# Score maps of a gated recurrence as 64x64 products, and a router that starts from unnormalised rows

## The edit

A map is made for two chunks of 64 tokens apart: distances 32 to 1 and the diagonal as two 64x64 products each, one for the upper and one for the lower half of the partitions, and distance 64 as one 64x64 product between the chunks. One bank holds a map, four banks serve in turn; VectorE multiplies and sums 448 columns instead of 1024 and copies two 64-column pieces into AT0. The state step takes the first 64 columns from AT with 64 rows and the second 64 from AT0 with 128 rows.

The router's weights are multiplied by the gain beforehand; logits come from xT, which is not normalised, and are multiplied by the reciprocal norm of each token (rstd turned to tokens) afterwards. The rows xn are no longer made: x is turned once, ScalarE writes it out twice (scaled for hm_dram, plain for xtok), and the gain is applied when an expert's gathered rows leave PSUM, now on VectorE. The tables of the first 32 blocks come straight from the rank within the expert; block numbers, overflow tables and the mixing weights stand behind them, the last two steps of them between the first and the second expert. The second load of gate and up weights waits for the logits instead of the norm.

```diff
-        AT = at_(13824, 16, P)
+        AT = at_(13824, 16, 64)
+        AT0 = at_(13824 + 1024, 16, 64)
...
-        def blocks(eng, body, first, end):
+        def blocks(eng, body, first, end, between=None):
 
 
             body(first // 2, 0, False, True)
+            if between:
+                between()
...
+            pool.wait_ge(MS["ti"], 2)
...
             act_e.wait_ge(MS["lgT"], 1)
-            nc.scalar.activation(lnb[0:36, :], PS[0:36, 0, :], ACT.Identity).then_inc(MS["lgs"], 1)
-            def weight_exps():
-                act_e.wait_ge(MS["rq"], 1)
-                nc.scalar.activation(rt[:, 0:16], rt[:, 0:16], ACT.Exp).then_inc(MS["rp"], 1)
-                act_e.wait_ge(MS["rq"], 2)
-                nc.scalar.activation(rt[:, 20:24], rt[:, 20:24], ACT.Exp).then_inc(MS["rp"], 1)
-
-            for g in range(16):
-                if g == 8:
-                    weight_exps()
+            nc.scalar.activation(sq2[0:36, 0, :], PS[0:36, 2, :], ACT.Identity).then_inc(MS["lgs"], 1)
+            act_e.wait_ge(sems["rc"], nth("rc", DEPTH, 41))
+            for g in range(8):
                 act_e.wait_ge(MS["tr"], g + 1)
-                qt, half = g % 8 // 2, g % 2
-                dst = (hmt[qt] if g < 8 else xtok[:, qt, :])[:, half * T:half * T + T]
-                nc.scalar.activation(dst, PS[:, 4 + g % 4, :], ACT.Identity).then_inc(MS["te"], 1)
-                if g < 8 and half:
+                qt, half = g // 2, slice(g % 2 * T, g % 2 * T + T)
+                nc.scalar.activation(hmt[qt][:, half], PS[:, 4 + g % 4, :], ACT.Identity, scale=rtok[:, qt:qt + 1])
+                nc.scalar.activation(xtok[:, qt, half], PS[:, 4 + g % 4, :], ACT.Identity).then_inc(MS["te"], 1)
+                if g % 2:
                     act_e.wait_ge(MS["te"], g + 1)
                     act_e.dma_start(hm_dram[qt * P:qt * P + P, :], hmt[qt]).then_inc(MS["hd"], 16)
...
-                    b = 2 + 2 * (i % 2)
-                    nc.vector.tensor_tensor(gtmp[:, :], PS[:, b:b + 2, :].rearrange("p a b -> p (a b)"),
-                                            gmask, ALU.mult).then_inc(v_ch, 1)
+                    b = 2 + i % 4
+                    nc.vector.tensor_tensor(gtmp[:, 0:GRAM], PS[:, b, 0:GRAM], gmask, ALU.mult).then_inc(v_ch, 1)
+                    nc.vector.tensor_copy(AT0[0:64, i, :], PS[0:64, b, GRAM:GRAM + 64])
                     v.wait_ge(v_ch, v_step())
-                    nc.vector.tensor_reduce(AT[:, i, :], gtmp[:, :].rearrange("p (l t) -> p t l", t=P),
-                                            AX.X, ALU.add).then_inc(sems["at"], 1)
+                    nc.vector.tensor_reduce(AT[:, i, :], gtmp[:, 0:GRAM].rearrange("p (l t) -> p t l", t=64),
+                                            AX.X, ALU.add).then_inc(v_ch, 1)
+                    v.wait_ge(v_ch, v_step())
+                    nc.vector.tensor_copy(AT0[64:P, i, :], AT[64:P, i, :]).then_inc(sems["at"], 1)
...
+            wge = par[:, M_WGE:M_WGE + 36 * KO].rearrange("p (c e) -> p c e", e=36)
+            nc.vector.tensor_tensor(wge, wge, gain8.unsqueeze(2).broadcast_to([P, KO, 36]), ALU.mult).then_inc(v_ch, 1)
...
+            nc.vector.tensor_copy(rtok, PS[:, 1, 160:160 + QT]).then_inc(sems["rc"], 1)
+            v.wait_ge(sems["rc"], nth("rc", DEPTH, 41))
             tt(lg[:, :, :], PS[:, 1, 0:144].rearrange("p (q e) -> p q e", e=36),
-                     over(par[:, M_BGE:M_BGE + 36], (QT, 36)), ALU.add).then_inc(v_ch, 1)
+               rtok.unsqueeze(2).broadcast_to([P, QT, 36]), ALU.mult).then_inc(v_ch, 1)
+            v.wait_ge(v_ch, v_step())
+            tt(lg[:, :, :], lg[:, :, :], over(par[:, M_BGE:M_BGE + 36], (QT, 36)), ALU.add).then_inc(v_ch, 1)
...
+            iota = par[:, M_IOTA:M_IOTA + P]
+            twice = oh12.unsqueeze(2).broadcast_to([P, 2 * QT, 2, NEXP])
+            ts(tok_at, twice, par[:, M_P:M_P + 1], None, ALU.mult)
+            tt(row_at, twice, par[:, M_ROW:M_ROW + 4 * QT].rearrange("p (j c) -> p j c", c=2).unsqueeze(3).broadcast_to(
+                [P, 2 * QT, 2, NEXP]), ALU.mult).then_inc(v_ch, 1)
+            v.wait_ge(v_ch, v_step())
             v.wait_ge(MS["rk"], 1)
-            ps_rank = PS[:, 1, 0:128].rearrange("p (q e) -> p q e", e=NEXP)
-            nc.vector.tensor_copy(cnt, PS[:, 1, 128:160]).then_inc(v_ch, 1)
-            v.wait_ge(v_ch, v_step())
+            for k, oh in enumerate((oh1, oh2)):
+                ins = tt(ranks[:, QT * k:QT * k + QT, :], PS[:, 1, 0:128].rearrange("p (q e) -> p q e", e=NEXP),
+                         oh[:, :, :], ALU.mult)
+            ins.then_inc(v_ch, 1)
+            v.wait_ge(v_ch, v_step())
+            rank8 = slot8[:, 1, :]
+            red(rank8, ranks, AX.X, ALU.add).then_inc(v_ch, 1)
+            v.wait_ge(v_ch, v_step())
+            tt(rankoh[:, :, :], iota[:, 0:TB].unsqueeze(1).broadcast_to([P, 2 * QT, TB]),
+               rank8.unsqueeze(2).broadcast_to([P, 2 * QT, TB]), ALU.is_equal).then_inc(MS["oh"], 1)
+            nc.vector.tensor_copy(counted, PS[:, 1, 0:160]).then_inc(v_ch, 1)
+            v.wait_ge(v_ch, v_step())
+            v.wait_ge(MS["tb"], 1)
+            ts(tables, PS[0:TB, 2, 0:2 * NEXP].rearrange("p (c b) -> p c b", b=NEXP), EMPTY, None, ALU.add
+               ).then_inc(MS["ti"], 1)
+            ps_rank = counted[:, 0:128].rearrange("p (q e) -> p q e", e=NEXP)
+            cnt = counted[:, 128:160]
...
+            def late_tables():
+                seen, at_p, at_q = (PS[0:TB, 7, 64 + NBLK * c:64 + NBLK * c + NBLK] for c in range(3))
+                rowx, rowy = inblk[0:TB, 0, :], inblk[0:TB, 1, :]
+                v.wait_ge(MS["tb"], 2)
...
+            def xgt_v(i, u):
+                v.wait_ge(MS["xt"], lin(i, u, 1, 1))
+                v.wait_ge(MS["gm"], lin(i, u, 2, -2))
+                tt(xgT[u % 2], turned_x[:, :, 0:TB], gain8.unsqueeze(2).broadcast_to([P, KO, TB]), ALU.mult
+                   ).then_inc(MS["xea"], 1)
...
+                xgt_v(i, u + 1)
...
+            xgt_v(0, 0)
+            blocks(v, moe_v, 0, NEXP, late_tables)
...
-                    if i >= 2:
-                        pe.wait_ge(sems["at"], nth("at", l, i - 1))
-                    b = 2 + 2 * (i % 2)
-                    t = slice(c * P, c * P + P)
+                    if i >= 4:
+                        pe.wait_ge(sems["at"], nth("at", l, i - 3))
+                    b = 2 + i % 4
+                    first, second = (slice(c * P + 64 * hb, c * P + 64 * hb + 64) for hb in range(2))
+                    mm(PS[0:64, b, GRAM:GRAM + 64], E[:, 0, first], E[:, 0, second], start=True, stop=True)
                     for j in range(LEVELS):
-                        mm(PS[:, b + j // 4, (j % 4) * P:(j % 4) * P + P], E[:, j, t], E[:, j, t],
-                           start=True, stop=True)
-                    mm(PS[:, b + 1, 3 * P:4 * P], kT[:, h, t], qT[:, h, t], start=True, stop=True
-                       ).then_inc(sems["gram"], 1)
+                        for hb, t in enumerate((first, second)):
+                            a, x = (E[:, j + 1, t], E[:, j + 1, t]) if j < LEVELS - 1 else (kT[:, h, t], qT[:, h, t])
+                            ins = mm(PS[64 * hb:64 * hb + 64, b, 64 * j:64 * j + 64], a, x, start=True, stop=True)
+                    ins.then_inc(sems["gram"], 1)
...
+                        ins = mm(PS[:, 6 + i % 2, h * P:h * P + 64], Vh[0:64, i, h * P:h * P + P], AT[0:64, 4 * h + i, :],
+                                 start=(h == 0), stop=(i == 0), skip_group_check=True)
+                    for h in range(4):
                         o = PS[:, 6 + i % 2, h * P:h * P + P]
-                        ins = mm(o, Vh[:, i, h * P:h * P + P], AT[:, 4 * h + i, :], start=True, stop=(i == 0))
+                        ins = mm(o[:, 64:P], Vh[:, i, h * P:h * P + P], AT0[:, 4 * h + i, :], start=False, stop=(i == 0),
+                                 skip_group_check=True)
                         if i:
-                            ins = mm(o, Sst[:, h, :], qT[:, h, i * P:i * P + P], start=False, stop=True)
+                            ins = mm(o, Sst[:, h, :], qT[:, h, i * P:i * P + P], start=False, stop=True,
+                                     skip_group_check=True)
                     ins.then_inc(sems["osum"], 1)
                 elif kind == "hn":
...
-            for c in range(KO):
-                pe.wait_ge(sems["xn"], nth("xn", DEPTH, 24 + c + 1))
+            def logits(c):
+
+                pe.wait_ge(sems["h"], nth("h", DEPTH, 8 + max(c, 3) + 1))
                 o = TB * (c % 2)
-                ins = mm(PS[o:o + 36, 2 * (c % 2), :], par[:, M_WGE + 36 * c:M_WGE + 36 * c + 36], xn[:, c, :],
-                         start=(c < 2), stop=(c >= 6))
-            ins.then_inc(MS["lgT"], 1)
+                return mm(PS[o:o + 36, 2 + c % 2, :], par[:, M_WGE + 36 * c:M_WGE + 36 * c + 36], xT[:, c, :],
+                          start=(c < 2), stop=(c >= 6))
+
+            def turn_tokens(g):
+
```

(177 more changed lines are left out.)

2 lines of the change are left out of this document (removed).

## What the kernel has to compute

```python
# recurrence, chunks of 64 tokens (4 heads, head size 128)
def step(S, xs):
    qc, kc, vc, lfc = xs
    b = jnp.cumsum(lfc, axis=2)
    diff = b[:, :, :, None, :] - b[:, :, None, :, :]
    decay = jnp.exp(jnp.where(causal, diff, -jnp.inf))
    A = jnp.einsum('bhtd,bhsd,bhtsd->bhts', qc, kc, decay)      # score map
    o = (jnp.einsum('bhts,bhsv->bhtv', A, vc)
         + jnp.einsum('bhtd,bhdv->bhtv', qc * jnp.exp(b), S))
    ...
# router and experts of the second block
hm = _rms_norm(x, g_ffn[l]).reshape(b * s, d)
group_logits = (t @ w_group + b_group)          # t = hm; 4 groups of 8 experts
g_sel = jnp.argmax(group_logits, axis=-1)
exp_logits = (t @ w_expert + b_expert)...
top_vals, top_idx = lax.top_k(sel_logits, TOP_K)
weights = jax.nn.softmax(top_vals, axis=-1) * g_w
...
hb = jax.nn.silu(xb @ w_gate[e]) * (xb @ w_up[e])
return hb @ w_down[e]
```

## Where the time went without the edit

| | |
|---|---|
| median of 3 runs | 2658.8 us (2652.59 to 2661.13) |
| the profiled execution | 2660.79 us, span 2659.0 us |
| busy: PE, DVE, ACT, POOL | 91%, 43%, 26%, 42% |
| 60 to 240 us (score maps, layer 0) | of 180.00 us PE 160.41 us, DVE 131.25 us, POOL 114.64 us |
| 960 to 1130 us (maps and states, layer 1) | of 170.00 us PE 153.37 us, DVE 115.28 us |
| 2090 to 2135 us (router) | of 45.00 us PE 26.02 us, DVE 31.38 us; DMA share 0.53 |
| 2135 to 2660 us (experts) | PE 432.80 us, DVE 72.83 us; DMA share 0.96, 383 GB/s |

### Its profile

How to read it: one execution, slowest core, us unless ns; L and a number is a source line. 1 busy time by engine, 2 the same in 40 slices (tenths; PEclk the granted TensorE clock), 3 DMA queues, 4 the chain that set the end, 5 groups by cost and what they waited for, 6 DMA issues and landing times.

```text
span 2659.0 us, 35267 instructions
## 1 busy us (share of the span) xinstructions
PE 2417.2 (91%) x12176; PEld 1745.6 (66%) x12176; DVE 1150.5 (43%) x1893; ACT 681.0 (26%) x1319; POOL 1119.7 (42%) x766
## 2 busy tenths in 40 slices
PE   7988899999998989899999999999998789887885
PEld 5777667888875868667888876776686433333332
DVE  5677685112236686684212345434564611111113
ACT  4332572111004333562111002224511411110111
POOL 4762204666775662205666764553155011111111
PEclk9999899999999999999999999999999999999997
DMA  4212202333332112102333332231134479999996
GB/s 140 64 48 68 60 10 70 96 95 95 95 95 72 56 48 86 43 10 79 97 101 95 121 88 71 80 92 53 45 90 160 165 314 405 409 407 403 412 411 269
DMA packets 78167, 373.32 MB, mean 140 GB/s; under 512 B 11233, under 2 KB 11361, under 8 KB 53345
## 3 DMA queue, kind: packets, MB, share of 16 engines
q1 hardware_dynamic: 71904, 360.23, 37.9%
q0 software_dynamic: 5280, 8.40, 1.0%
q10 hardware_dynamic: 864, 3.15, 0.3%
HBM read 368.06 MB, written 12.58 MB: 143 GB/s over the span
## 4 chain that ended last, share of the span: by engine, by line
PE 69%; DMA 13%; DVE 10%; issue 3%; ACT 2%; POOL 2%; SPq 0%; DVEq 0%; POOLq 0%; ACTq 0%
PE PS L1996 16%; PE PS L1998 16%; PE PS L1997 16%; DMA arena<-w_up 12%; PE PS L2619 4%; PE PS L2356 2%; PE PS L2385 2%; PE PS L2059 2%; PE PS L2370 1%; PE PS L2646 1%; PE PS L2333 1%; PE PS L2046 1%; DVE arena L1251 1%; POOL arena L605 1%; PE PS L2108 1%
## 5 line engine op out<-in xcount | busy, mean ns | idle before, releaser
L581 POOL TENSOR_SCALAR whi<-ring 128x1024 fp32r<-128x1024 f32 x256 | 288.4, 1127 | 987.4 <-PE PS L1998 787.6
L584 POOL TENSOR_TENSOR wlo<-ring,whi 128x1024 fp32r<-128x1024 f32 x256 | 649.1, 2536 | 21.3
L1997 PE MATMUL PS<-xl,whi 128*128 128x512 f32 x1376 | 539.4, 392 | 0.0
L1996 PE MATMUL PS<-xh,whi 128*128 128x512 f32 x1312 | 523.8, 399 | 13.1 <-POOL wlo L584 6.9
L1998 PE MATMUL PS<-xh,wlo 128*128 128x512 f32 x1312 | 513.0, 391 | 0.0
L2619 PE MATMUL PS<-arena,xraw 128*64 128x512 f32 x512 | 251.2, 641 | 61.6 <-DMA arena<-w_up 60.8
L1997 PEld LDWEIGHTS PS<-xl,whi 128*128 128x128 f32 x1376 | 261.0, 190 | 53.9 <-issue 3.4
L1996 PEld LDWEIGHTS PS<-xh,whi 128*128 128x128 f32 x1312 | 247.9, 189 | 71.3 <-issue 13.3
L1998 PEld LDWEIGHTS PS<-xh,wlo 128*128 128x128 f32 x1312 | 247.6, 189 | 52.4
L2620 PE MATMUL PS<-arena,xraw 128*64 128x512 f32 x512 | 252.4, 644 | 0.0
L2619 PEld LDWEIGHTS PS<-arena,xraw 128*64 128x64 f32 x512 | 70.4, 146 | 206.2 <-issue 204.6
(11 more groups left out here) (469 smaller groups left out, 4137.0 us busy)
## 6 DMA issues: line engine op xcount, KB each, us to landing
ring<-ring_w SPq DMA_DIRECT2D x280, 512.0 KB, 3.5
arena<-w_gate SPq DMA_DIRECT2D x64, 1024.0 KB, 25.3
arena<-w_up SPq DMA_DIRECT2D x64, 1024.0 KB, 27.5
xraw<-w_down SPq DMA_DIRECT2D x32, 1024.0 KB, 29.2
arena<-w_down SPq DMA_DIRECT2D x30, 1024.0 KB, 28.9
arena<-y_dram SPq DMA_DIRECT2D x8, 512.0 KB, 7.1
xT<-xT_in SPq DMA_DIRECT2D x2, 1024.0 KB, 6.7
out<-arena SPq DMA_DIRECT2D x4, 512.0 KB, 2.6
```

The costliest lines, as they stand in the source:

```text
L581: nc.gpsimd.tensor_scalar(hi, ring[:, t % RING, :], 1.0, 0.0, ALU.mult, ALU.add).then_inc(sems["whi"], 1)
L584: nc.gpsimd.tensor_tensor(wlo[:, t % RING, :], ring[:, t % RING, :], hi, ALU.subtract).then_inc(sems["split"], 1)
L1996: mm(out, a[0], b[0], start=start, stop=False, skip_group_check=skip_group_check)
L1997: mm(out, a[0], b[1], start=False, stop=False, skip_group_check=skip_group_check)
```

## Timing with the edit

The edit hardly moved the run time (-0.42%).

| | before | after |
|---|---|---|
| median, 12 runs each | 2653.95 us (2651.71 to 2661.13) | 2647.41 us (2618.04 to 2675.66) |
| ratio | | 0.9958, 95% interval 0.9944 to 0.9972 |
| profiled execution | 2660.79 us, span 2659.0 us | 2675.17 us, span 2673.4 us |

The medians of all twelve lie 6.5 us apart. The steps are some 28 us, and the mean granted clocks of the groups are 0.963, 0.951 to 0.953 and 0.940 to 0.942. No run before was near such a step.

A forecast was written before the change was run, and what follows sets the result against it. TensorE, or the vector chain it waits for, was taken to set the end of all three stretches. Terms +2 - 12 + 7 - 5 = -8, with 6 us of further waits freed about -14 us: 2645 us, range 2618 to 2672.

The forecast's parts named there:

- Score maps on TensorE: First-block score maps: 30 half-width records take 1.7 us, so nearly unchanged, -0.1 to +0.2 us per map, +2 us over 32.
- Waits for VectorE in the maps: Score maps: 12 of TensorE's 14.1 us of waits for VectorE's reduction go, and a further 6 us of waits behind it.
- State step: Use of the maps in the state step: four products of two records become eight, eight steps about 1 us more each, +7 us.
- Router: Before the first expert: logits start from raw rows, without waiting for the norm's multiplies; first expert product about 5 us sooner.
- hides behind: Router: the 4.2 us gather is hidden by VectorE's chain, within the 5 us gain.
- The way to the slower side: Score maps: records have a 0.11 us floor, maps take 3.3 us, 32 cost 49 us, 2692 us in all; slower: 0.14.

## Afterwards

### Why the prediction was right in its sum and wrong in its terms

The main cause of the measured time is a gain of about 36 us from shorter score maps and what lies between them, against which most runs lose 28 or 56 us because TensorE's granted clock stays at half for about 75 us in one first-block layer or in both, from just ahead of the first state step (the products of the maps with the values) to the end of that stage. The one run of twelve at the mean clock of the kernel before (0.963) took 2618.0 us, for 2654.0 us before; eight stand 28 us above it and three twice that. With two pauses of 0.87 us in each layer filled with wide products the changed kernel took 2620.1 us in the median and never more than 2622.6 us. The forecast, 2645 us for 2647.4 us measured, was near by luck: it put the gain at 14 us where the work itself gives 36, and the loss by the clock at nothing where the median run loses 28. It also started from 2658.8 us, the median of three runs, where twelve give 2654.0 us.

For a run in which the clock doesn't stay down the parts add up to the gain: 38.0 us from the first map to the turn of the keys in the two layers, 3.5 us in the router, less 6.4 us for the state step, 35.1 us in all.

- **Score maps on TensorE: mis-sized.** The forecast was +2 us over 32 maps, on the ground that a half-width record takes half of 0.11 us and that there are nearly twice as many. Thirty records take 1.0 us, 0.03 us each, against 1.78 us before: 0.78 x 32 = 25 us less. What was left out is that the two 64x64 products of a level lie in different halves of the array's columns and run at the same time. The expert products of the kernel before are such pairs, and its timeline has them starting together, 0.43 us apart from the next:

```profile
2141.42 0.59 PE L2619 MATMUL PS<-arena,xraw 128*64 128x512 f32 x1
2141.42 0.59 PE L2620 MATMUL PS<-arena,xraw 128*64 128x512 f32 x1
2141.85 0.59 PE L2619 MATMUL PS<-arena,xraw 128*64 128x512 f32 x1
```

The Trainium skill, page "TensorEngine Tiling (Array Packing)", section "Key Properties", says that tiles work independently and can load weights and multiply in parallel; by the 1.0 us, the trace agrees: half of 0.11 us for each of thirty records in turn would be 1.7 us. No run takes the pairs apart.

- **Waits for VectorE in the maps: the wait went, most of the time did not.** 12 of the 14.1 us that TensorE waited for the line that ends a map were to go, and 6 us more behind them. The wait is 4.3 us now, about 10 us less. But TensorE's idle time from the first map to the turn of the keys fell by only 4.4 us in the two layers together (30.8 to 26.4 us), as other waits grew. In layer 0 TensorE waits ahead of the projections' first pass for GpSimd's split of the weights 4.9 us, where it was 3.4 us, and for one ScalarE line 3.3 us, where it was 1.6 us. The stretch still became 38.0 us shorter: 25 us are the maps, 4.4 us the idle time, and the remaining 8.6 us are less busy time of TensorE in its other work, which had a mean clock of 0.94 and 0.96 in this stretch before and 0.99 after. So beyond the maps 13.0 us came of the 18 us forecast, and most of them not as idle time.
- **State step: right in kind, right or low in size.** +7 us was forecast for twice the products. The changed kernel at full clock is 6.4 us longer than with state products of 128 columns (2618.0 us, one run, and 2611.6 us); in the kernel before, the same narrow form costs 13 us between medians of the runs without a step, 9 us of them by the records.
- **Router: right in sign, 5 us forecast, 3.5 us measured** (with the router's part alone 2651.7 us for 2655.2 us). The step that failed is that the gather "hides behind" VectorE's chain. It did not do so in the kernel before either: there the gather of 4.16 us started at 2128.49 us, behind the tables, and the first expert product waited for the rows that it brought. Now the gather waits for the rows to reach memory, 7.05 us from the issue of the last store, and takes 7.32 us. VectorE, which was held to be the last, has its last router step done at 2142.0 us and then waits 3.3 us for the gathered rows.
- **The clock: not in the forecast at all.** The kernel before ran its state steps at 1.00 in its trace, and the forecast took its durations as given. In both kernels TensorE pauses twice for 0.87 us between turning the keys and the first state step. After the change the clock fell there in both layers of the profile: in the first layer half a microsecond before any narrow product of the state step had run, in the second within 0.1 us of the first of them. With 128-column state products it fell too, in one of the two layers traced, and was full again within 5 us; with the 64-column products, and the 62-column compression products between the state steps, it stayed at half to the end of the stage. Four products of 512 columns behind the first state step were enough to bring it back within 8 us (runs of 2626.9 to 2634.6 us); eight of 64 columns in their place were not (up to 2681.8 us, eight of twelve runs with a step). The Trainium skill, page "TensorE: Matmul & The Clock Gate", section "What's actually happening", describes a gate that sets TensorE to half or full by how busy it has lately been and that watches on a clock of its own. By the runs, "busy" is not the busy share that the profile shows (71.88 of 76 us at half clock); that the same program falls in one run and not in the next fits the second part, which no run here shows by itself.
- **The way to the slower side** named a floor of 0.11 us a record whatever its width. It does not exist for 64-column weights in pairs (0.03 us). It is near the truth for products with 128 weight columns: eight such records of 64 columns took 1.03 us in the state step, 0.13 us each.

What stays open is why the fall is so frequent after the change. One run of twelve has none, eight have one and three have two, 14 of 24 layers, against two of twenty layers with the narrow state products in the kernel before. Of six layers traced with the old 128x128 maps none fell at the pauses, of eight traced with the new 64x64 maps and the pauses left open six did, so the maps or the moment at which the pauses come have a part that no run shows. Whether the kernel before ever falls at these pauses and comes back at once, as its wide state products would allow, was not seen. Nor is it shown whether closing the pauses or the wide work in them keeps the clock up.

### What to carry to other kernels

Look at the granted clock stage by stage, and at several runs of one program: a change that makes TensorE's products narrow can shorten the work and still lose the time, when the clock falls at a short pause ahead of them and nothing wide follows to bring it back. A few wide products whose results nobody uses, in the pause or right behind it, cost 2 to 11 us here and save 28 us a fall; keeping the state products at 128 columns was better still, 2611.6 us for 2647.4 us. Count pairs of products in different column halves as one when pricing them. And a wait that goes for one engine can come back for another: check the idle time of the whole stretch, not the one wait.

### What the runs showed of the hardware

- Pairs of f32 products with 64 weight columns and 64 moving columns, one for each half of the output partitions: 27 records in 0.82 us, 0.03 us a record, against 0.11 us for 128x128. That the two of a pair run together is read from this and from the expert products, whose pairs start at the same time.
- In the state step an f32 product with 128 weight columns gains nothing from fewer moving columns: eight records of 64 columns 1.03 us, of 128 columns 0.89 us.
- A stretch in which TensorE is busy for 71.88 of 76 us can be at half clock nearly from end to end (mean 0.51). The same 16 compression records take 1.84 us at full and 3.31 us at half clock.
- One program can have run times in steps: 2618, 2647 and 2675 us, by the number of layers in which the clock stayed down.
- VectorE's copy of 64x64 within SBUF took from 0.19 to 1.87 us, median 0.48 us. In the profile after, nine of the 32 copies found no GpSimd operation under way and took 0.19 us; each of the other 23 began during a GpSimd operation with two inputs and ended 0.04 to 0.07 us behind it.
